# Expert gate/up bias products on alternating halves of the partitions, and the gated activation shared differently between ScalarE and VectorE

**Trace summary.** How to read it: one execution, slowest core, us unless ns; L and a number is a source line. 1 busy time by engine, 2 the same in 40 slices (tenths; PEclk the granted TensorE clock), 3 DMA queues, 4 the chain that set the end, 5 groups by cost and what they waited for, 6 DMA issues and landing times. The chain is left out here.

```text
span 1818.9 us, 23521 instructions
## 1 busy us (share of the span) xinstructions
PE 1702.7 (94%) x8030; PEld 1342.2 (74%) x8030; DVE 1423.8 (78%) x1461; ACT 1119.4 (62%) x1124; POOL 218.0 (12%) x234
## 2 busy tenths in 40 slices
PE   5999887889999579999999999999999999999995
PEld 4658654448887568888888888888888888888884
DVE  3269676552344659999999999999999999999994
ACT  3443456552233257777777777777777777777773
POOL 0000000000000321111211121111112111211100
PEclk8999889689999589999999999999999999999998
DMA  6411300012344369999999999999999999999990
GB/s 214 132 36 52 100 1 25 1 54 88 107 142 177 146 218 364 377 366 353 372 374 353 366 371 373 359 364 372 372 358 367 369 359 364 375 369 358 357 372 16
DMA packets 107106, 468.10 MB, mean 257 GB/s; under 512 B 17563, under 2 KB 19803, under 8 KB 74220
## 3 DMA queue, kind: packets, MB, share of 16 engines
q1 hardware_dynamic: 93600, 442.54, 63.9%
q0 software_dynamic: 11344, 24.32, 5.3%
q10 hardware_dynamic: 2108, 0.53, 0.1%
HBM read 459.82 MB, written 23.11 MB: 266 GB/s over the span
## 5 line engine op out<-in xcount | busy, mean ns | idle before, releaser
L1834 DVE TENSOR_TENSOR lo<-raw,hi 128x2048 fp32r<-128x2048 f32 x384 | 868.5, 2294 | 54.4 <-ACT hi L1656 52.2
L1656 ACT ACTIVATE hi<-raw 128x2048 fp32r<-128x2048 f32 x384 | 732.6, 1918 | 160.0 <-PE bank L1447 158.4
L1445 PE MATMUL bank<-hi,xT_hi 128*128 128x512 f32 x1024 | 406.3, 397 | 7.0 <-DVE xT_lo L1839 4.5
L1447 PE MATMUL bank<-hi,xT_lo 128*128 128x512 f32 x1024 | 400.9, 392 | 0.0
L1446 PE MATMUL bank<-lo,xT_hi 128*128 128x512 f32 x1024 | 400.3, 391 | 0.0
L1445 PEld LDWEIGHTS bank<-hi,xT_hi 128*128 128x128 f32 x1024 | 193.5, 189 | 45.8 <-DVE xT_lo L1839 4.9
L1447 PEld LDWEIGHTS bank<-hi,xT_lo 128*128 128x128 f32 x1024 | 193.1, 189 | 40.9
L1446 PEld LDWEIGHTS bank<-lo,xT_hi 128*128 128x128 f32 x1024 | 193.5, 189 | 38.3
L1445 PE MATMUL bank<-hi,aT_hi 128*128 128x512 f32 x512 | 203.9, 398 | 3.4 <-DVE aT_lo L1839 3.4
L1446 PE MATMUL bank<-lo,aT_hi 128*128 128x512 f32 x512 | 200.5, 392 | 0.0
L1447 PE MATMUL bank<-hi,aT_lo 128*128 128x512 f32 x512 | 200.3, 391 | 0.0
(11 more groups left out here) (282 smaller groups left out, 2055.3 us busy)
## 6 DMA issues: line engine op xcount, KB each, us to landing
raw<-w_gate_up SPq DMA_DIRECT2D x256, 1024.0 KB, 8.3
raw<-w_down SPq DMA_DIRECT2D x128, 1024.0 KB, 7.2
w_raw<-w_in SPq DMA_DIRECT2D x16, 1024.0 KB, 5.1
hankel<-vec_dram POOLq DMA_DIRECT2D x4, 1024.0 KB, 6.4
w_raw<-w_out SPq DMA_DIRECT2D x4, 1024.0 KB, 4.9
x_in<-x SPq DMA_DIRECT2D x4, 512.0 KB, 6.9
x<-x SPq DMA_DIRECT2D x1, 2048.0 KB, 7.7
w_raw<-w_branch_a SPq DMA_DIRECT2D x2, 1024.0 KB, 5.8
```

The costliest lines, as they stand in the source:

```text
L1445: te.matmul(out, a[0], b[0], start=first, stop=False)
L1447: return te.matmul(out, a[1], b[0], start=False, stop=last)
L1656: ac.activation(hi[k][:], raw[slot(s, p, m, RAW)][:], ACT.Copy).then_inc(unit_hi, 1)
L1834: ve.tensor_tensor(lo[k][:], raw[slot(s, p, m, RAW)][:], hi[k][:].bitcast(F32), ALU.subtract).then_inc(unit_lo, 1)
```

**Timings so far.**

| | before |
|---|---|
| median of 3 runs | 1824.6 us |
| profiled execution | 1820.84 us, span 1818.9 us |
| TensorE (PE) busy | 1702.7 us, 94% |
| VectorE (DVE) busy | 1423.8 us, 78% |
| ScalarE (ACT) busy | 1119.4 us, 62% |
| GpSimd (POOL) busy | 218.0 us, 12% |
| mean granted TensorE clock | 0.958 |

**Reference program.**

```python
def clamped_swiglu(hu):
    glu, lin = hu[..., ::2], hu[..., 1::2]
    glu = jnp.minimum(glu, 7.0)
    lin = jnp.clip(lin, -7.0, 7.0)
    return glu * jax.nn.sigmoid(1.702 * glu) * (lin + 1.0)

def run_block(args):                        # one block of up to 128 rows of one expert
    tok, g, e = args
    xb = x_pad[tok]                         # (128, 1024)
    hu = xb @ w_gate_up[e] + b_gate_up[e]   # (1024, 2048) weights
    y = clamped_swiglu(hu) @ w_down[e] + b_down[e]
    return y * g[:, None]
```

**Patch.** The bias tile is laid out on 128 partitions: the first 64 hold high and low part of columns 0 to 1023, the last 64 those of columns 1024 to 2047. The four bias products are issued in the order of banks 0, 2, 1, 3, so that they take the lower and the upper 64 partitions in turn. ScalarE makes the sigmoid straight from PSUM, without the limit, and also copies the linear half plus 1 from PSUM. VectorE multiplies the gate half by the sigmoid, limits that product to the value it has at 7, and clips the copy of the linear half in SBUF: three instructions of VectorE where there were four, two of ScalarE where there was one.

```diff
+GLU_TOP = 7.0 / (1.0 + math.exp(-1.702 * 7.0))
-    b_parts = sb("b_parts", [2 * NE, 2 * D], 188, F32R)
+    b_parts = sb("b_parts", [P, D], 188, F32R)
-    pick = [sb(f"pick{i}", [2 * NE, P], 204 + 0.5 * i, F32R) for i in range(2)]
+    pick = [sb(f"pick{i}", [P, P], 204 + 0.5 * i, F32R) for i in range(2)]
...
+        def add_bias(chosen_row):
+            for n in (0, 2, 1, 3):
+                rows = slice((n // 2) * 2 * NE, (n // 2) * 2 * NE + 2 * NE)
+                i = te.matmul(bank[:, n, :], chosen_row[rows, :], b_parts[rows, (n % 2) * 512:(n % 2) * 512 + 512],
+                              start=False, stop=True)
+            return i
...
-            for n in range(4):
-                i = te.matmul(bank[:, n, :], pick[p][:], b_parts[:, n * 512:n * 512 + 512], start=False, stop=True)
-            i.then_inc(hu_made, 1)
+            add_bias(pick[p]).then_inc(hu_made, 1)
...
-            te.wait_ge(lin_made, 2 * s - 1)
+            te.wait_ge(glu_made, s)
...
         def sigmoid(s):
-            ac.wait_ge(glu_made, s + 1)
-            ac.activation(sg[:], glu[:], ACT.Sigmoid, scale=1.702).then_inc(sg_made, 1)
+            v = hu.rearrange("p (f two) -> p f two", two=2)
+            ac.wait_ge(hu_made, s + 1)
+            if not (isinstance(s, int) and s == 0):
+                ac.wait_ge(act_made, s)
+            ac.activation(sg[:], v[:, :, 0], ACT.Sigmoid, scale=1.702).then_inc(sg_made, 1)
+            ac.activation(lin[:], v[:, :, 1], ACT.Copy, bias=1.0).then_inc(lin_out, 1)
...
         def swiglu(s, p, between=None):
-            ve.wait_ge(hu_made, s + 1)
             v = hu.rearrange("p (f two) -> p f two", two=2)
-            ve.tensor_scalar(glu[:], v[:, :, 0], 7.0, None, ALU.min).then_inc(glu_made, 1)
             if between is not None:
                 split(s, p, between)
-            ve.tensor_scalar(lin[:], v[:, :, 1], 7.0, -7.0, ALU.min, ALU.max).then_inc(lin_made, 1)
+            ve.wait_ge(sg_made, s + 1)
+            ve.wait_ge(lin_out, s + 1)
+            ve.tensor_tensor(glu[:], v[:, :, 0], sg[:], ALU.mult).then_inc(glu_made, 1)
+            ve.tensor_scalar(lin[:], lin[:], 8.0, -6.0, ALU.min, ALU.max).then_inc(lin_made, 1)
             ve.wait_ge(glu_made, s + 1)
-            ve.wait_ge(lin_made, 2 * s + 1)
-            ve.scalar_tensor_tensor(lin[:], lin[:], 1.0, glu[:], ALU.add, ALU.mult).then_inc(lin_made, 1)
-            ve.wait_ge(lin_made, 2 * s + 2)
-            ve.wait_ge(sg_made, s + 1)
-            ve.tensor_tensor(act_rows[:], lin[:], sg[:], ALU.mult).then_inc(act_made, 1)
+            ve.wait_ge(lin_made, s + 1)
+            ve.scalar_tensor_tensor(act_rows[:], glu[:], GLU_TOP, lin[:], ALU.min, ALU.mult).then_inc(act_made, 1)
```

More of the change, by code:

```diff
@@ L1119, in moe @@
     gateT = sb("gateT", [P, P], 2)
-    hot64 = sb("hot64", [2 * NE, NE], 2.5)
-    b_raw = sb("b_raw", [2 * NE, 2 * D], 4)
-    b_parts = sb("b_parts", [2 * NE, 2 * D], 188, F32R)
+    hot128 = sb("hot128", [P, NE], 2.5)
+    b_raw = sb("b_raw", [P, D], 4)
+    b_parts = sb("b_parts", [P, D], 188, F32R)
     down_raw = sb("down_raw", [P, D], 12)
@@ L1195, in moe @@
     hu_made, glu_made, sg_made, act_made = sem("hu_made"), sem("glu_made"), sem("sg_made"), sem("act_made")
-    lin_made = sem("lin_made")
+    lin_out, lin_made, more_lin = sem("lin_out"), sem("lin_made"), sem("more_lin")
     y_out = sem("y_out")
@@ L1282, in sync @@
         sp.wait_ge(proj_step, after_branches)
-        sp.dma_start(b_raw[0:NE, :], io["b_gate_up"][0]).then_inc(bias_in, 16)
-        sp.dma_start(b_raw[NE:2 * NE, :], io["b_gate_up"][0]).then_inc(bias_in, 16)
         for i in range(4):
+            half = slice((i // 2) * D, (i // 2) * D + D)
+            sp.dma_start(b_raw[i * NE:(i + 1) * NE, :], io["b_gate_up"][0][:, half]).then_inc(bias_in, 16)
             sp.dma_start(down_raw[i * NE:(i + 1) * NE, :], io["b_down"][0]).then_inc(bias_in, 16)
@@ L1332, in pool @@
         pl.memset(ones[:], 1.0).then_inc(moe_consts, 1)
-        pl.memset(hot64[:], 0.0).then_inc(moe_consts, 1)
+        pl.memset(hot128[:], 0.0).then_inc(moe_consts, 1)
         pl.iota(token_i[:], pattern=[[P, NT], [0, TOPK]], base=-S, channel_multiplier=1).then_inc(moe_consts, 1)
@@ L1337, in pool @@
                          pattern=[[1, P]], channel_multiplier=-1).then_inc(moe_consts, 1)
[L1338 to L1342, removed]
+        for i in range(4):
+            if i:
+                pl.wait_ge(moe_consts, 5 + i)
+            pl.affine_select(out=hot128[:], in_=hot128[:], compare_op=ALU.not_equal, fill=1.0, base=-i * NE,
+                             pattern=[[-1, NE]], channel_multiplier=1).then_inc(moe_consts, 1)
         pl.wait_ge(mem["mT_lo_out"], 8)
@@ L1345, in pool, with wait_step @@
         pl.iota(row_index[:], pattern=[[P, NT]], base=0, channel_multiplier=1).then_inc(moe_consts, 1)
-        def wait_step(semaphore, value, met=(b_parts_made, 1)):
+        def wait_step(semaphore, value, met=(b_parts_made, 2)):
             value = value if isinstance(value, int) else pl.snap(value)
@@ L1365, in late @@
             pl.tensor_copy(gate_col[p][:], gateT[:, bass.ds(SLOTS * e, 1)]).then_inc(late_cols, 1)
-            pl.tensor_copy(pick[p][:], hot64[:, bass.ds(e, 1)].to_broadcast([2 * NE, P])).then_inc(late_cols, 1)
+            pl.tensor_copy(pick[p][:], hot128[:, bass.ds(e, 1)].to_broadcast([P, P])).then_inc(late_cols, 1)
         def store(e, p):
@@ L1384, in pool @@
         pl.wait_ge(h2_stored, 16 * NT)
-        pl.wait_ge(b_parts_made, 1)
+        pl.wait_ge(b_parts_made, 2)
         token_col(0, 0)
@@ L1398, in pool @@
         pl.wait_ge(x2_stored, 16)
-        pl.wait_ge(moe_consts, 9)
+        pl.wait_ge(moe_consts, 11)
         for t in range(NT):
@@ L1431, in more_rows @@
             pl.tensor_copy(dest_col[0][:], tokT[:, bass.ds(column, 1)]).then_inc(more_cols, 1)
-            pl.tensor_copy(pick[0][:], hot64[:, bass.ds(e, 1)].to_broadcast([2 * NE, P])).then_inc(more_cols, 1)
+            pl.tensor_copy(pick[0][:], hot128[:, bass.ds(e, 1)].to_broadcast([P, P])).then_inc(more_cols, 1)
             pl.indirect_dma_start(xg[0][:], None, io["h2_dram"], bass.IndirectOffsetOnAxis(tok_col[0][:], 0),
@@ L1466, in tensor @@
         m.then_inc(logits_made, 1)
-        te.wait_ge(moe_consts, 7)
+        te.wait_ge(moe_consts, 9)
         te.wait_ge(chosen_made, 1)
@@ L1541, in down_step @@
                 i.then_inc(unit_done, 1)
-        te.wait_ge(b_parts_made, 1)
+        te.wait_ge(b_parts_made, 2)
         te.wait_ge(tableT_out, 2)
@@ L1607, in more_products @@
             te.wait_ge(more_cols, 4 * n + 4)
-            for q in range(4):
-                i = te.matmul(bank[:, q, :], pick[0][:], b_parts[:, q * 512:q * 512 + 512], start=False, stop=True)
-            i.then_inc(more_hu, 1)
+            add_bias(pick[0]).then_inc(more_hu, 1)
             te.wait_ge(more_act, n + 1)
@@ L1626, in scalar @@
     def scalar(ac):
-        ac.wait_ge(bias_in, 96)
+        ac.wait_ge(bias_in, 128)
         ac.activation(b_parts[:], b_raw[:], ACT.Copy).then_inc(b_hi_made, 1)
@@ L1679, in scalar @@
         ac.wait_ge(tableT_out, 2)
-        ac.wait_ge(b_parts_made, 1)
+        ac.wait_ge(b_parts_made, 2)
         for m in range(4):
@@ L1767, in split_biases @@
         ve.wait_ge(b_hi_made, 1)
-        ve.tensor_tensor(b_parts[NE:2 * NE, :], b_raw[NE:2 * NE, :], b_parts[NE:2 * NE, :].bitcast(F32), ALU.subtract)\
-            .then_inc(b_parts_made, 1)
+        for i in (1, 3):
+            low = slice(i * NE, (i + 1) * NE)
+            ve.tensor_tensor(b_parts[low, :], b_raw[low, :], b_parts[low, :].bitcast(F32), ALU.subtract).then_inc(b_parts_made, 1)
     mem["norm_x2"] = norm_x2
@@ L1776, in vector @@
         norm_x2(ve, NT - 1)
-        ve.wait_ge(moe_consts, 8)
+        ve.wait_ge(moe_consts, 10)
         ve.wait_ge(proj_step, after_out)
@@ L1906, in more_vectors @@
             ve.tensor_scalar(glu[:], v[:, :, 0], 7.0, None, ALU.min).then_inc(more_glu, 1)
-            ve.tensor_scalar(lin[:], v[:, :, 1], 7.0, -7.0, ALU.min, ALU.max).then_inc(lin_made, 1)
+            ve.tensor_scalar(lin[:], v[:, :, 1], 7.0, -7.0, ALU.min, ALU.max).then_inc(more_lin, 1)
             ve.wait_ge(more_glu, n + 1)
-            ve.wait_ge(lin_made, 2 * NE + 2 * n + 1)
-            ve.scalar_tensor_tensor(lin[:], lin[:], 1.0, glu[:], ALU.add, ALU.mult).then_inc(lin_made, 1)
-            ve.wait_ge(lin_made, 2 * NE + 2 * n + 2)
+            ve.wait_ge(more_lin, 2 * n + 1)
+            ve.scalar_tensor_tensor(lin[:], lin[:], 1.0, glu[:], ALU.add, ALU.mult).then_inc(more_lin, 1)
+            ve.wait_ge(more_lin, 2 * n + 2)
             ve.wait_ge(more_sg, n + 1)
```

**Outcome.** Run time went down by 0.64%.

The kernel after the change takes 1810.4 us (median of 4 runs, 1809.07 to 1813.05), the kernel before 1824.28 us (median of 4). The ratio is 0.9936 with a 95% interval of 0.9923 to 0.9949: 13.9 us less by the medians. The profiled executions have spans of 1818.9 us before and 1806.9 us after.

What follows compares the result with a forecast made beforehand. The prediction took TensorE, busy for all 200.00 us of the expert stretch shown, to bound the kernel. It summed 1824.6 - 14.4 (bias products) + 1 (first step) to about 1811 us, with 8 chances in 10 for 1806 to 1820 us.

Steps and rivals of the forecast that it cites:

- That only time taken from TensorE's own queue shortens a step, and work taken from VectorE or given to ScalarE does not: Expert stage: TensorE, busy all 200.00 us, sets the pace; relieving VectorE or loading ScalarE changes nothing unless one becomes late.
- The size, about 0.45 us in each step and 14.4 us in all: Bias products: half of their 1.12 us, less turnaround, goes: about 0.45 us a step, 14.4 us over 32 steps.
- The estimate that a pair takes the time of one product, plus an unchanged turnaround at both ends: Bias block: each pair takes one product's time; half of 1.12 us less the end turnarounds goes, about 0.45 us.
- The fear that the weight loads hold a pair apart: Bias block: weight loads, four in 0.76 us, separate the pair; block shrinks only about 0.3 us, time near 1816 us.
- The picture of neighbours in the queue that stream together because they alternate between the halves: Bias products: neighbours on different partition halves and banks should stream together in pairs, saving about 0.45 us a step.
- The forecast's hint: Four 512-column score products on alternating halves took 1.13 us, suggesting pairs overlap; called a hint, not a proof.
- That the very first step, where nothing hides the activation, gets about 1 us longer, once: First step: nothing hides the activation chain, which is about 1 us longer, once.
- The total: Whole kernel: about 1811 us, 8 chances in 10 for 1806 to 1820 us; faster by over 0.2% 0.86.
- The case for a slower kernel: Expert steps: no overlap, ScalarE's extra 1.1 us makes TensorE wait about 0.2 us each; about 1831 us; slower 0.05.

**Why the prediction was right, and where it was not.**

**The main cause of the 13.9 us is that the upper 64 partitions work through their bias products while the lower 64 work through theirs.** The block of four falls from 1.12 to 0.66 us, and each of 30 steady steps by 0.48 us, 14.4 us in all. With the bias part of the change alone the kernel took 1804.67 us against 1821.5 us, and its 30 steps took 1059.71 us, like the whole change. With all four products on the lower half, and everything else of that layout kept (so that half of the columns get another bias), it took 1822.35 us against 1822.0 us, and the steps were back at 1074.07 us.

**That only time taken from TensorE's own queue shortens a step, and work taken from VectorE or given to ScalarE does not,** was right for the steady steps. VectorE's busy time fell by 53.4 us over the kernel, and with the activation alone the 30 steps took 1074.07 us, not a hundredth less than before. ScalarE's extra pass of 1.01 us ended when its next weight unit began, and TensorE had no idle time from 1000 to 1200 us. It was not right at the two ends of the pipeline. The first step became longer (below). In the last expert TensorE waits for VectorE, and with VectorE's shorter work it went on 1.28 us earlier, and about as much with the activation part alone (15.35 us behind the last bias products against 16.61 us). The forecast had no such term.

**The size, about 0.45 us in each step and 14.4 us in all,** was right: 0.46 us by the block and 0.48 us by the step, 14.4 us over 30 steps where the forecast counted 32. The estimate that a pair takes the time of one product, plus an unchanged turnaround at both ends, holds. The fear that the weight loads hold a pair apart did not come true: the four loads take 0.30 us together, where they took 0.76 us.

**The picture of neighbours in the queue that stream together because they alternate between the halves** was wrong in its detail. Issued in the order of banks 0, 1, 2, 3, lower half twice and then upper half twice, the block was 0.66 us too. With three on the lower half and the last one on the upper it was 0.89 us, one product of about 0.23 us more than with two on each, and the last of the four in the queue was the second to start, 0.01 us behind the first. The fuller half sets the block, and the order did not matter in the orders that ran. The forecast's hint was that four score products of the attention, on alternating halves, took 1.13 us. It pointed the right way, as their records start two by two within 0.01 us, but all of them alternate, so it could not tell whether alternation is needed.

On this the Trainium skill is both borne out and contradicted. "TensorEngine Tiling (Array Packing)", section "Key Properties", says that different tiles can load weights and multiply in parallel, and the 0.66 us agree. "TensorE: Matmul & The Clock Gate" of the Trainium skill, Part 3, section "The mechanism", says that matmuls start and end strictly in program order. By that rule the order 0, 1, 2, 3 would take three products' time, about 0.9 us by an estimate from the 0.89 us of three products on one half. The block took 0.66 us, and the measurement decides: the starts did not keep the program's order. What was seen of the end agrees with the page: the increment on the last product reached VectorE only after the fuller half's last product, 1.01 us behind the block's start.

**That the very first step, where nothing hides the activation, gets about 1 us longer, once,** is the term that was mis-sized: it is 5.5 us longer (32.95 against 27.45 us). The forecast had no term for two things. First, TensorE now waits for ScalarE, which still had a copy for the base rows and its 1.28 us table load to do, so TensorE's stop, from the first bias product to the next full product, grew from 3.70 to 6.69 us, 3.0 us. Second, behind that stop the granted clock was at the 1.2 GHz level, with products 0.43 us apart until 682.45 us, which cost 2.5 us (26.26 against 23.75 us for the rest of the step). With the table loaded ahead of the wait the stop was 5.03 us and the low clock cost 1.65 us. That the longer stop is what brought the clock down is likely, as the traces with stops of up to 3.70 us there kept the full clock, but it is not shown.

**The total** still met the forecast of 1811 us, with luck. The profiled spans differ by 12.0 us: 14.4 us in the steady steps, 1.6 us between the last bias products and the end (1.28 us of it VectorE's shorter work), and 1.5 us ahead of the first bias products, which the change does not explain, less 5.5 us in the first step. So the loss in the first step, 4.5 us larger than forecast, was partly offset by a gain that was not forecast and by the spread from run to run.

**The case for a slower kernel** was that the products do not overlap and that ScalarE's extra pass holds up TensorE by 0.2 us in each step. Neither came: the block shrank by 0.46 us, and the steps are as long with the whole change (1059.67 us for 30) as with the bias part alone (1059.71 us).

**What to carry to other kernels.**

Where TensorE's queue is full, small products with 64 rows are worth laying out so that the two halves of the partitions share them evenly: the fuller half sets the time, and the order mattered little here. Work taken from an engine that is not last is worth nothing in the steady steps. The pipeline's first and last pass, where nothing hides the chain, have to be priced by what else is in those engines' queues at that moment, table loads among it. A longer stop of TensorE can cost more than itself, as the clock may be at its lower level when work begins again.

**What was not expected of the hardware.**

- A bias product for the upper half runs beside the first of the lower half even when it is the last of four in the queue (block 0.89 us, and it starts 0.01 us behind the first). Its increment of the semaphore, on which VectorE waits, came only when the fuller half was done: VectorE began 1.01 us behind the block's start, against 0.78 us with two products on each half. For the order 0, 1, 2, 3 the records do not name the first three products, so that the third in the queue starts second there is inferred from the block's length.
- In the first step TensorE stops, from the first bias product to the next full product, for a time that differs by kernel. After stops of 3.24 to 3.70 us the products went on at 0.23 us; after 5.03 us they slowed to 0.43 us two products later; after 6.69 us (the whole change) and 7.35 us (the activation part alone) they were slow from the start. Each is one trace. The stop's length alone does not decide it. In the last expert TensorE sat idle for 2.61 us with the whole change, before the product at 1778.45 us, and for 2.61 us again in the same kernel with the sigmoid's table loaded early:

```profile
1778.02 0.50 PE L1447 MATMUL bank<-hi,aT_hi 128*128 128x512 f32 x1 [2.61 <-DVE aT_lo L1853]
```

  In the first of these traces the products went on 0.43 us apart, with the granted clock at 0.50 from 1778.45 to 1781.60 us. In the second they went on 0.23 us apart, with the clock at 1.00 from 1778.30 to 1781.60 us. What makes the difference is open.
- VectorE's clip of the linear half took 683 ns from SBUF to SBUF, where it had taken 1219 ns with every second element read from PSUM. The Trainium skill's "VectorE: DVE Perf Modes", section "Mode 2×_2P — use both read ports for one tensor", ties the faster mode for float32 to operands in SBUF with one source tensor; this agrees with it, but stride and memory changed together here.
